# Six matmuls of a constant tile in the attention steps that have no weight tile

### What is the reference?

```python
def first_block(x, c, ...):
    for l in range(DEPTH):
        ...
        x = residual_add(x, swiglu(h, ffn_w_gate[l, 0], ffn_w_up[l, 0], ffn_w_down[l, 0]), ...)
        y = token_mixer(h, mix_w_in[l], ...)      # moba, stick-breaking, causal softmax (MLA)
        x = residual_add(x, y, norm_post[l, 1], mod[:, 1, 2], 1.0)
        x = residual_add(x, swiglu(h, ffn_w_gate[l, 1], ffn_w_up[l, 1], ffn_w_down[l, 1]), ...)

def second_block(x, positions, ...):
    for l in range(DEPTH):
        ...
        o_a = nsa_attention(q_a, k_cmp, v_cmp, k_slc, v_slc, k_win, v_win, ...)
        o_b = diff_attention(q_b, k_b, v_b, ...)
        o_c = chunked_sgu(uv_c, ...)
        mixed = (gates[:, :, 0] * (o_a @ w_branch_a[l]) + gates[:, :, 1] * (o_b @ w_branch_b[l])
                 + gates[:, :, 2] * (o_c @ w_branch_c[l]))
        x = x + mixed @ w_out[l]
        x = x + (jax.nn.silu(h @ w_ffn1[l]) * (h @ w_ffn3[l])) @ w_ffn2[l]
```

### What does the change do?

A tile `idle` of 128x384 float32r is set to 1.0 once by GpSimd. `keep_busy` waits until every open projection bank has been read and then runs six 128x128 by 128x256 matmuls of that tile into PSUM bank 4; nothing reads what they write. It is called in `beside` where no weight tile and nothing else is done: in steps 9 and 10 of the first attention, in steps 6 to 10 of the third, and in steps 4, 6, 8 and 11 to 18 of the one of the second block. That is 36 calls and 216 matmuls in all.

```diff
+BESIDE = 6
...
+        idle = sb("idle", [384], F32R)
...
+        s_idle = ctx.enter_context(nc.semaphore("s_idle"))
...
+            def keep_busy():
+
+                pe.wait_ge(*T.nth("pj_out", T.n["fills"]))
+                for _ in range(BESIDE):
+                    mm(ps[:, 4, 0:S], idle[:, 0:P], idle[:, P:P + S], start=True, stop=True)
...
+            pe.wait_ge(s_idle, 1)
             pe.wait_ge(s_const, 16)
...
                     elif s == 7:
                         slot = tile()
                         features(open_fill(), slot, width=128, chunks=1).then_inc(*T.counts("tile_used"))
+                    elif s > 8:
+                        keep_busy()
...
                             merge_branch(1)
                         else:
                             merge_gate()
+                    else:
+                        keep_busy()
...
                         project("features")
                     elif s in (7, 9):
                         project("tokens")
+                    elif s in (4, 6, 8) or s > 10:
+                        keep_busy()
...
             g.dma_start(blk[:, 0:N_BLOCK1], block1_in[:, 0:N_BLOCK1]).then_inc(s_blk1, 16)
+            g.memset(idle[:, :].bitcast(F32), 1.0).then_inc(s_idle, 1)
```

### What does the profiler show before the change?

The page is one execution under the profiler, slowest core; times in us unless marked ns, Lnnn a source line. Parts: engine busy times, 40 slices in busy tenths (PEclk is TensorE's granted clock), DMA queues, the critical chain, the costliest instruction groups (busy, mean ns, idle before and its releaser), DMA issues.

```text
span 2632.2 us, 43807 instructions
## 1 busy us (share of the span) xinstructions
PE 2444.6 (93%) x16456; PEld 2198.4 (84%) x16456; DVE 1649.7 (63%) x2386; ACT 1213.5 (46%) x1574; POOL 73.2 (3%) x141
## 2 busy tenths in 40 slices
PE   3998998989989999998989988999999889999998
PEld 2997987879979988877979987699899886898997
DVE  6877666656768776666565554455655555455655
ACT  3444456444445444554344454355544444364443
POOL 0100000000000000000000000000000000000000
PEclk8999999999999999989999998899999988899999
DMA  7875554436656774544435533144455441244452
GB/s 305 283 282 185 192 184 156 158 128 224 252 179 246 281 256 144 185 152 161 160 129 186 180 128 128 53 153 160 172 183 191 145 145 65 98 157 163 176 183 104
DMA packets 74142, 461.53 MB, mean 175 GB/s; under 512 B 8272, under 2 KB 8416, under 8 KB 27648
## 3 DMA queue, kind: packets, MB, share of 16 engines
q1 hardware_dynamic: 53424, 384.33, 40.6%
q0 software_dynamic: 19120, 70.43, 7.6%
q10 hardware_dynamic: 1440, 4.62, 0.5%
HBM read 458.30 MB, written 1.05 MB: 175 GB/s over the span
## 4 chain that ended last, share of the span: by engine, by line
PE 85%; ACT 5%; DVE 4%; issue 4%; DMA 1%; DVEq 1%; ACTq 0%; SPq 0%
PE ps L628 19%; PE ps L374 15%; PE ps L375 15%; PE ps L376 15%; PE ps L630 10%; ACT whi L971 2%; PE ps L507 1%; PE ps L458 1%; PE ps L435 1%; PE ps L474 1%; DMA set_a<-in_ada 1%; PE ps L487 1%; PE ps L473 1%; DVE wlo L1414 1%; PE ps L508 1%
## 5 line engine op out<-in xcount | busy, mean ns | idle before, releaser
L1414 DVE TENSOR_TENSOR wlo<-raw,whi 128x2048 fp32r<-128x2048 f32 x360 | 824.2, 2291 | 282.0 <-ACT whi L971 263.1
L971 ACT ACTIVATE whi<-raw 128x2048 fp32r<-128x2048 f32 x360 | 687.5, 1910 | 245.4 <-PE ps L376 239.5
L628 PE MATMUL ps<-hx,whi 128*128 128x512 f32 x2112 | 755.9, 401 | 34.2 <-DVE hx L1484 29.2
L630 PE MATMUL ps<-hx,wlo 128*128 128x256 f32 x2112 | 596.0, 282 | 0.0
L628 PEld LDWEIGHTS ps<-hx,whi 128*128 128x128 f32 x2112 | 400.3, 190 | 134.0 <-DVE hx L1484 31.2
L374 PE MATMUL ps<-hx,whi 128*128 128x256 f32 x1680 | 498.1, 297 | 12.6 <-DVE hx L1482 7.3
L375 PE MATMUL ps<-hx,whi 128*128 128x256 f32 x1680 | 482.5, 287 | 0.0
L376 PE MATMUL ps<-hx,wlo 128*128 128x256 f32 x1680 | 482.0, 287 | 0.0
L374 PE MATMUL ps<-yhi,whi 128*128 128x256 f32 x1440 | 410.8, 285 | 0.0
L375 PE MATMUL ps<-ylo,whi 128*128 128x256 f32 x1440 | 408.1, 283 | 0.0
L376 PE MATMUL ps<-yhi,wlo 128*128 128x256 f32 x1440 | 407.8, 283 | 0.0
(11 more groups left out here) (250 smaller groups left out, 2588.5 us busy)
## 6 DMA issues: line engine op xcount, KB each, us to landing
raw<-in_w SPq DMA_DIRECT2D x360, 1024.0 KB, 4.8
adat<-in_ada POOLq DMA_DIRECT2D x128, 512.0 KB, 4.5
raw<-in_ada SPq DMA_DIRECT2D x4, 512.0 KB, 11.5
blk<-in_block POOLq DMA_DIRECT2D x2, 990.5 KB, 5.0
set_a<-in_ada SPq DMA_DIRECT2D x3, 512.0 KB, 25.2
raw<-in_ada ACTq DMA_DIRECT2D x2, 512.0 KB, 12.0
set_b<-in_ada ACTq DMA_DIRECT2D x2, 512.0 KB, 17.6
x<-in_x SPq DMA_DIRECT2D x1, 1024.0 KB, 18.9
```

What stands on the lines that cost most here:

```text
L628: mm(ps[:, bank + i, :].rearrange("p (a s) -> p a s", a=2), whi[:, slot, col:col + P], hx[:, :, k, :], start=(k == 0), stop=False)
L630: last = mm(ps[:, bank + i, 0:S], wlo[:, slot, col:col + P], hhi[:, k, :], start=False, stop=(k == KD - 1))
L971: A(whi[:, slot, :], raw[:, slot, :], ACT.Copy).then_inc(*T.counts("hi_ready"))
L1414: tt(wlo[:, slot, :], raw[:, slot, :], whi[:, slot, :].bitcast(F32), ALU.subtract)\
```

### What were the times without the change?

| | us |
|---|---|
| median of three runs | 2637.39 (2629.34 to 2640.12) |
| the profiled execution | 2633.77 |
| its span | 2632.2 |
| TensorE busy | 2444.6 (93%) |
| VectorE busy | 1649.7 (63%) |
| ScalarE busy | 1213.5 (46%) |
| mean granted TensorE clock | 0.953 of full |

### Faster or slower?

The edit hardly moved the run time (+0.44%).

The changed kernel takes 2643.18 us (median of 20 runs, 2637.36 to 2648.98) where the kernel before takes 2630.28 us (median of 20 runs beside them, 2624.84 to 2640.12). The ratio is 1.0044, with a 95% interval of 1.0035 to 1.0054: slower by 0.44%, some 12 us. The forecast was 2638 us, about 1 us slower than the 2637.39 us that three runs of the kernel before had given. Its twenty runs give 2630.28 us, so it is the differences that can be compared: +1 us forecast, some 12 us measured.

What follows compares the result with a forecast made beforehand. TensorE, busy 93% of the span, was taken to bound the kernel. Second block's attention -4 us, third and first attentions together +5 us, sum about +1 us: 2638 us, range 2626 to 2659.

Steps and rivals of the forecast that it cites:

- The price of a call: Each six-matmul call: 0.71 us at full clock, about 1.42 us at half; 25.6 us if all on the path at full clock.
- The second block's attention: Last steps: calls bring the clock back, 3 us a layer gained; steps 4, 6, 8, 11 take back about 1 us; -4 us over two layers.
- The third attention: First block: six matmuls don't fill the 3.70 us softmax wait, the clock falls, four calls follow at half price: +2 us a layer.
- The first attention, in its own steps: First block's first attention: two calls at its end cost +0.5 us a layer.
- The forecast's way to a clear loss: All calls paid at half clock: up to 51 us, likelier 27 us, giving 2664 us; slower by over 0.5% had chance 0.23.

Runs made afterwards that it cites:

- the waits alone: Changed kernel with all 36 calls and their waits for the projection banks kept, but no matmul in them: 2638.57 us against 2630.45 us before.
- the tile alone: Changed kernel with the tile, its memset and the wait at the start kept, all `keep_busy` calls removed: 2632.31 us against 2631.08 us before.

### Why the prediction held in its range and missed the size

The forecast was 2638 us (2626 to 2659), about 1 us slower than a first median of 2637.39 us; measured was 2643.18 us against 2630.28 us, some 12 us slower (ratio 1.0044, 1.0035 to 1.0054). That the time lies in the range is in part luck: the slow side of the range was meant for calls that are paid at half clock, and the loss came in another way.

The times are split below into the part at full clock (span x mean granted clock) and what half clock costs (span x the rest), as means over the timed runs.

The main cause of the loss is the pair of calls at the end of the first attention. With them TensorE's clock falls to half in the stick-breaking attention that follows, where no call stands (with these calls alone 23.9 us at half clock in each layer, where the trace of before has none in the first and 17.1 us in the second). Alone, these 4 calls (24 matmuls, both layers) made the kernel 13 us slower, 2.4 us of it work and 10.5 us half clock. With them taken out of the changed kernel and all 32 others left, the kernel was faster than before, at a ratio of 0.9978 (0.9965 to 0.9992), and 18 us faster than the change by mean span. The other calls pay for themselves: they add 26.0 us at full clock and take 32.2 us off the half clock's cost.

Step by step:

- The price of a call. It was put at 0.71 us, from 0.118 us a matmul, and at 25.6 us for all if everything is on the path. From the call's first matmul to the next step's first is 0.89 us at full clock, 0.18 us over six times 0.118 us; the profile shows 6.7 us of idle time put down to issue before the weight loads of the 36 calls, 0.19 us a call, which fits. Of 36 x 0.89 = 32 us some 5 us would then hide in waits, an estimate: measured over many runs, the kernel's time at full clock (span x mean granted clock) grew by 27.2 us. With twelve matmuls in each call it grew by another 24.8 us of the 25.6 us streamed.
- The second block's attention. The forecast was 3 us a layer gained in the late steps, 1 us given back by the calls of steps 4, 6, 8 and 11, so 4 us over both layers. The traces show the changed kernel 1.95 us further ahead over this stage in each layer, 3.9 us in all. Two late steps take 6.63 us instead of 8.80 us, as forecast (6.7 us). The reason was half wrong: the clock was expected to fall once before the calls bring it back, and it did not fall at all. The earlier calls, counted as mere cost, had a part in that: with the late calls alone the clock fell for 6.8 us in each layer, and the kernel took the time of before (ratio 0.9998). They do not secure it, as with twelve matmuls in every call, early and late, the clock fell for 3.4 us in each layer; why is open.
- The third attention. Forecast +2 us a layer; the traces show +1.3 and +1.5 us. The clock does fall in the long wait, as forecast, but for 3.4 us, where it was 10.2 and 6.8 us before; behind the wait stand the groups of matmuls. The price was right in sign and near in size.
- The first attention, in its own steps. Forecast +0.5 us a layer, in the traces +1.5 us. This is a mis-sized term, worth 2 us.
- The step that failed: the sum has terms only for the attention steps that hold calls, and so takes every other stretch to run as before. The stretches with calls add up to +1.9 us between the two traces (1.50 + 1.26 - 1.95 in the first layers, 1.51 + 1.48 - 1.95 in the second), against the +1 us forecast. The profiled spans differ by 10.1 us (2642.3 - 2632.2), so 8.2 us come from stretches with the same instructions and another clock. The stick-breaking attention put on 5.8 us in the first layer and 1.5 us in the second.

The forecast's way to a clear loss, calls that don't bring the clock back and are all paid at half clock, is not what happened: the mean granted clock rose from 0.953 to 0.960. That higher clock still lost, since it gives back 15.5 us and the matmuls that buy it take 27.2 us.

What can be said of how the calls reach the next stretch: in every profiled kernel the clock first falls about 40.5 us after the split of the same weight tile, at the end of the first attention. Where nothing is in steps 9 and 10, it stays down for 6.8 us; with the calls it comes back after 3.4 us. About 85 us after that tile, in the sparse steps of stick-breaking, the clock falls again, and not in all kernels. It was lost there for 13.7 us or more in all ten such stretches (two layers of five profiled kernels) with calls or waits in steps 9 and 10, and in two of eight without. These are single executions, and the clock of one kernel differs from run to run (0.948 to 0.957 before). The waits alone, with no matmul, leave the first stretch at 6.8 us, shift the work behind by some 0.2 us, and still cost 7.0 us of clock. This points to a small shift of the work or of the clock's return as what decides the fall; which of the two, and why a shift of 0.2 us would be enough, was not isolated. That the waits' 7.0 us come from steps 9 and 10 is read from the trace only; they were not run alone there.

The Trainium skill (TensorE: Matmul & The Clock Gate, Part 1) names two states of the clock, 1.2 and 2.4 GHz. The traces agree: windows that lie wholly within a stretch read 1.00 or 0.50. The Trainium skill also says there that activity releases the throttle. In the trace of before a busy engine was not enough: from 1684 to 1688 us the profile has TensorE busy for 4.00 of 4.00 us, with float32 matmuls of 15 or 64 rows or 64 columns and transposes, and the clock stayed at 0.50.

### What carries over to other kernels?

Filler matmuls in a stretch that TensorE bounds are paid nearly in full, here up to 0.89 us for six (27.2 us for 36 groups), and are worth it only where they remove more half clock than that. Here this was so in the second block's attention, where the clock before stays down for 20.5 us, and only with the early calls too (2 us gained a layer, against 0 with the late calls alone). Judge such a change by span x clock and span x (1 - clock) over many runs and by the clock of every stretch, also of those that were not touched: four calls at the end of one attention cost 10.5 us of half clock, which the traces show in the next attention. Place the groups one by one; here the set without its worst 4 calls turned +0.44% into -0.22%.

### What did the runs show of the hardware?

- A stretch with TensorE busy all the time can run at half clock for 20.5 us, here with float32 matmuls of 15 or 64 rows or 64 columns and transposes (about 1681 to 1701 us before). With six 128x128 matmuls of 256 columns in each step of about 3 us, and groups also in the steps before, it stayed at 1.00 in both layers; with twelve it fell for 3.4 us in both.
- The split of a run in span x c and span x (1 - c) is steady: the full-clock part of three kernels with the same matmuls (before, the waits alone, the tile alone) is 2507.9, 2507.8 and 2508.0 us, while their half-clock cost is 121.8, 128.8 and 122.3 us. The spread of the runs of one kernel, 2624.84 to 2640.12 us before, is for the greatest part clock: the spans of 27 runs go from 2621.8 us at 0.957 to 2641.5 us at 0.948.
- Waits without any matmul, which add some 0.2 us of delay at the end of the first attention and leave the full-clock part of the kernel as it was, moved its time by 7 us (ratio 1.0025, 1.0012 to 1.0039), through the clock alone.
